# Attention with the keys on partitions, in a two-layer hybrid mixer

## The chip, the core and the metric

The kernel runs on one core of one Trainium2 chip. The metric is the time on the device in microseconds (us) of one execution, the lower the better. The core has TensorE (PE; its weight loads are shown as PEld), VectorE (DVE), ScalarE (ACT), GpSimd (POOL) and SyncE (SP), which run side by side and wait for one another by semaphores. TensorE writes to PSUM; VectorE and ScalarE read PSUM and SBUF; GpSimd reads SBUF only.

## What is computed

Two layers over 512 tokens of width 1024. A layer projects its normed input to a short convolution, an attention with three parts, a retention, a pooling and the gates of these four branches, merges them, projects, and adds a feed-forward part. The attention is what the change touches (the number of blocks chosen, 16, is not less than the 8 that there are, so the selected part is plain causal attention, and the window of 512 covers the sequence, so that part is causal too):

```
s_c = einsum('bsgjd,bngd->bgjsn', q, k_c)          # 31 compressed keys
p_c = masked_softmax(s_c, mask_c) * mask_c
o_cmp = einsum('bgjsn,bngd->bsgjd', p_c, v_c)
s = einsum('bgqjd,bgkd->bgjqk', q, k)              # twice: selected, window
p = softmax(where(k <= q, s, -1e30))
o_slc, o_win = einsum('bgjqk,bgkd->bqgjd', p, v)
g = sigmoid(zg)                                    # 3 gates for each token and head
o = g[0] * o_cmp + g[1] * o_slc + g[2] * o_win
```

There are 8 query heads of 64 channels in 2 groups (g); the 4 heads of a group (j) share one key and value head.

## The kernel before

Activations lie transposed: channels on partitions, 512 tokens along the row. All large products are projections of the tokens with weight tiles of 128 x 1024 that stream in through a ring of three buffers. Each weight tile is split in two parts (`w_hi` by ScalarE, `w_lo` by GpSimd) and so is each input; a chunk of 128 channels is three matmuls of 512 columns (`product`, the lines L1105 to L1107). A tile has eight chunks, so 24 matmuls, and accumulates in one of two PSUM banks `acc`. VectorE empties the bank (`take`, L648 for most tiles), and only then may TensorE start the tile after the next.

A layer runs in stages: A (12 tiles: keys, values, queries and gate logits of the attention), B (32 tiles: inputs of the retention, the convolution and the pooling), J (8 rounds of gates and branches), O, U and D (output and feed-forward). The side work (attention, retention, convolution, pooling) is laid into stage B by hand. A B tile is cut in quarters of six matmuls; there are 4 x 32 = 128 slots, and the table `SIDE` says what follows the quarter of each slot. Every engine walks the same table in the same order and does its own share of each entry, so one engine's order is as fixed as the other's. TensorE's share of an entry stands between two quarters of a projection: if it has to wait, the projection waits too.

The attention takes 64 units (query tile of 128 tokens, branch, head) in slots 4 to 71. Two heads of different groups go as a pair. `scores` (L1254): queries of one tile on partitions against the keys up to them, 64 rows of the array for each head, the two heads in the upper and lower half of the array. VectorE adds the causal mask and takes the row maximum in one pass (L821), ScalarE takes the exponent with the sum of the row (L511) and scales by gate over sum (L517), TensorE turns each 128 x 128 block of probabilities (`turn`, L1262), VectorE copies it out of PSUM (L840), and `values` (L1280) multiplies it with the values, the two heads in the left and right half of the array. The compressed keys go by four entries `cmp_scores` (L1241 on TensorE, L798 to L800 on VectorE) and `cmp_turn` (L1291). The retention follows in slots 68 to 127 (`ret_scores` L1304, `ret_values` L1314, `ret_var` L1321). The pooling's running sums (`mean`) are in the slots of tiles 14 to 16 of stage B, the convolution (`conv`) in those of tiles 7, 10 and 13. Near the end of stage A VectorE rotates the last queries (L688 to L692, the tile `qT`) and finishes the compressed keys (L776).

## Time and profile before

| | |
|---|---|
| three runs, us | 2168.34, 2176.33, 2175.61 |
| median, us | 2175.61 |
| profiled execution, span from first to last instruction, us | 2172.4 |
| mean granted TensorE clock in it | 0.984 |
| busy, us: PE, DVE, ACT, POOL | 2098.2, 1257.8, 659.7, 815.5 |

The span is what the profiled execution took from its first to its last instruction; the page gives no other time of it. Matmuls are pipelined and their records overlap, so a busy share near 100% only says that TensorE had something under way. What one costs is read from start to start. A record of a group of instructions gives its count and its mean duration; a row of the timeline gives the start, the time to the end of the last of the merged instructions, the engine, the line and the count. An fp32 matmul stands in the records as two instructions.

### The profile page before, as it was taken

The page shows a single profiled execution, that of the slowest core. Times are in us where ns is not written, and L with a number is a line of the kernel's source. Part 1 is how long each engine was busy: PE and PEld are TensorE (multiplying, and loading weights), DVE is VectorE, ACT ScalarE, POOL GpSimd, SP SyncE. Part 2 cuts the span into 40 slices and gives each one's busy share as a digit, 9 for nine tenths or more (in the row PEclk, how much of TensorE's full clock was granted, in tenths as well). Part 3 has the DMA queues.
Part 4 walks back from the last instruction along what each step waited for, and adds up shares of the span by engine and source line. Part 5 has one row for each costly group of instructions (what it writes and reads, how often), then busy time and mean ns, then how long its engine had stood idle before and what let it go on. Part 6 is the DMA issues. An engine that isn't in the chain of part 4 may idle for free.

```text
span 2172.4 us, 31302 instructions
## 1 busy us (share of the span) xinstructions
PE 2098.2 (97%) x9834; PEld 1648.3 (76%) x9834; DVE 1257.8 (58%) x1856; ACT 659.7 (30%) x961; POOL 815.5 (38%) x340
## 2 busy tenths in 40 slices
PE   6999989999999999999999999889999999999997
PEld 5766667788888788888877666667888887888885
DVE  8666776722224888872156668666222278888613
ACT  2244433233332222222223444223332323222222
POOL 3422122344444444435533211233444443444442
PEclk9999999999999999999999999999999999999998
DMA  5311122222222222223232111222222222222322
GB/s 182 106 54 49 42 71 79 78 97 97 97 97 97 89 96 97 97 79 125 97 119 88 55 41 50 68 92 79 97 96 97 97 97 92 96 95 97 105 99 104
DMA packets 57128, 194.86 MB, mean 90 GB/s; under 512 B 6864, under 2 KB 7248, under 8 KB 56912
## 3 DMA queue, kind: packets, MB, share of 16 engines
q1 hardware_dynamic: 52272, 186.14, 25.1%
q10 hardware_dynamic: 4768, 7.61, 1.4%
q8 instruction: 48, 0.79, 0.1%
q14 instruction: 40, 0.33, 0.0%
HBM read 186.64 MB, written 2.10 MB: 87 GB/s over the span
## 4 chain that ended last, share of the span: by engine, by line
issue 70%; POOL 24%; PE 5%; POOLq 1%; DVE 0%; DVEq 0%; ACT 0%
POOL w_lo L413 24%; PE acc L1105 2%; PE acc L1106 2%; PE acc L1107 2%; POOLq L409 0%; POOLq L411 0%; DVE x L1092 0%; DVE rstd L1089 0%; POOLq L413 0%; PE s L1408 0%; DVE x L1079 0%; ACT rstd L583 0%; DVE ssq L1007 0%; DVEq L179 0%; DVE xg_hi L615 0%
## 5 line engine op out<-in xcount | busy, mean ns | idle before, releaser
L413 POOL TENSOR_TENSOR w_lo<-w_raw,w_hi 128x1024 fp32r<-128x1024 f32 x336 | 815.3, 2427 | 1330.6 <-ACT w_hi L429 1319.8
L1105 PE MATMUL acc<-xg_hi,w_hi 128*128 128x512 f32 x1904 | 783.7, 412 | 17.7 <-DVE xg_lo L616 10.5
L1107 PE MATMUL acc<-xg_hi,w_lo 128*128 128x512 f32 x1904 | 750.1, 394 | 0.0
L1106 PE MATMUL acc<-xg_lo,w_hi 128*128 128x512 f32 x1904 | 749.2, 394 | 0.0
L429 ACT ACTIVATE w_hi<-w_raw 128x1024 fp32r<-128x1024 f32 x336 | 355.0, 1057 | 897.2 <-PE acc L1107 826.0
L1105 PEld LDWEIGHTS acc<-xg_hi,w_hi 128*128 128x128 f32 x1904 | 362.3, 190 | 130.9 <-issue 46.2
L1106 PEld LDWEIGHTS acc<-xg_lo,w_hi 128*128 128x128 f32 x1904 | 363.0, 191 | 76.7 <-issue 7.3
L1107 PEld LDWEIGHTS acc<-xg_hi,w_lo 128*128 128x128 f32 x1904 | 361.8, 190 | 78.1
L985 DVE TENSOR_TENSOR work<-acc,rstd 128x512 f32<-128x512 f32 x64 | 44.1, 690 | 254.7 <-PE acc L1107 254.5
L1105 PE MATMUL acc<-act_hi,w_hi 128*128 128x512 f32 x352 | 137.2, 390 | 0.4 <-POOL w_lo L413 0.4
L1107 PE MATMUL acc<-act_hi,w_lo 128*128 128x512 f32 x352 | 137.0, 389 | 0.0
L1106 PE MATMUL acc<-act_lo,w_hi 128*128 128x512 f32 x352 | 137.0, 389 | 0.0
L1079 DVE SCALAR_TENSOR_TENSOR x<-acc,x 128x512 f32 x16 | 11.1, 693 | 174.7 <-PE acc L1107 174.7
L1041 DVE TENSOR_TENSOR work<-work 128x512 f32<-128x512 f32 x44 | 105.6, 2399 | 1.5
L991 DVE SCALAR_TENSOR_TENSOR work<-work,acc 128x512 f32<-128x512 f32 x64 | 44.0, 688 | 105.4 <-PE acc L1107 105.4
L1105 PE MATMUL acc<-y_hi,w_hi 128*128 128x512 f32 x256 | 99.7, 389 | 0.0
L1107 PE MATMUL acc<-y_hi,w_lo 128*128 128x512 f32 x256 | 99.6, 389 | 0.0
L1106 PE MATMUL acc<-y_lo,w_hi 128*128 128x512 f32 x256 | 99.6, 389 | 0.0
L564 ACT ACTIVATE work<-work 128x512 f32<-128x512 f32 x44 | 27.8, 632 | 199.5 <-DVE work L1034 199.5
L1032 DVE TENSOR_SCALAR work<-work,vec 128x512 f32<-128x512 f32 x44 | 83.4, 1895 | 7.1 <-DVE work L1030 7.0
L1105 PEld LDWEIGHTS acc<-act_hi,w_hi 128*128 128x128 f32 x352 | 66.1, 188 | 14.8 <-POOL w_lo L413 1.2
L1107 PEld LDWEIGHTS acc<-act_hi,w_lo 128*128 128x128 f32 x352 | 66.1, 188 | 13.8
(190 smaller groups left out, 2205.5 us busy)
## 6 DMA issues: line engine op xcount, KB each, us to landing
w_raw<-weights_dram SPq DMA_DIRECT2D x339, 512.0 KB, 3.2
x<-xT_dram SPq DMA_DIRECT2D x8, 256.0 KB, 5.3
rot<-rq ACTq DMA_DIRECT2D x16, 128.0 KB
rot<-rk ACTq DMA_DIRECT2D x16, 128.0 KB
dec<-decay_dram ACTq DMA_DIRECT2D x8, 256.0 KB, 4.0
out_dram<-x SPq DMA_DIRECT2D x8, 256.0 KB, 2.2
con<-consts_dram SPq DMA_DIRECT2D x1, 1598.0 KB, 9.9
w1k<-w_dram SPq DMA_DIRECT2D x2, 512.0 KB, 9.3
```

The source lines that it names most:

```text
L413: nc.gpsimd.tensor_tensor(w_lo[:, k, :], w_raw[:, k, :], w_hi[:, k, :].bitcast(F32), ALU.subtract).then_inc(lo_ready, 1)
L429: nc.scalar.activation(w_hi[:, slot, :], w_raw[:, slot, :], ACT.Copy).then_inc(hi_ready, 1)
L564: nc.scalar.activation(work[:, 2, :], work[:, 1, :], ACT.Tanh, scale=0.5).then_inc(silu_ready, 1)
L985: ve.tensor_tensor(work[:, n, :], acc[n % 2][:, :], rstd[:, :], ALU.mult).then_inc(acc_free, 1)
L991: ve.scalar_tensor_tensor(out=work[:, n, :], in0=work[:, n, :], scalar=1.0, in1=acc[n % 2][:, :], op0=ALU.add, op1=ALU.mult).then_inc(acc_ ...
L1032: cf(ve.tensor_scalar(c, u, tap(2), None, ALU.mult))
L1041: cf(ve.tensor_tensor(t, t, v, ALU.mult))
L1079: ve.scalar_tensor_tensor(out=x_c, in0=a3, scalar=0.5, in1=x_c, op0=ALU.mult, op1=ALU.add).then_inc(acc_free, 1)
L1105: mm(tile, w_h, right_hi, start=first, stop=False)
L1106: mm(tile, w_h, right_lo, start=False, stop=False)
L1107: return mm(tile, w_l, right_hi, start=False, stop=last)
```

## The change

The scores are computed transposed, with the keys on partitions and the 512 queries along the row, so that the probabilities come out as `values` needs them. What a row maximum gave before comes now from a separate pass.

- `max` (16 entries a layer, slots 4 to 26): one-pass matmuls of rounded queries `q_r` and keys `k_r` with the queries on partitions, four heads' tiles in the four banks `s`; VectorE adds the causal mask in place and puts each row's maximum, negated, in a column of `table`. `cmp_max` does it for the compressed keys. `max_turn` (slot 30) turns the table, and ScalarE copies it to `shift`.
- `scores` (8 pairs of branch and head j, two visits each): for each of the four key tiles a one-pass matmul adds the row of `shift` to the bank, then the fp32 product follows. A visit takes key tiles 0 and 3, or 1 and 2, both groups: four banks. ScalarE takes the exponent from PSUM; GpSimd zeroes what lies above the diagonal (`affine_select`); `values` runs over up to 512 queries at once.
- `sums` (VectorE) adds the four key tiles of a pair, `sum` (TensorE) adds over partitions with a matrix of ones.
- `share` (VectorE, three times a layer): reciprocal of the denominators times the gates, split in two; `merge` (TensorE, 12 times): spreads a head's row over its 64 channels; VectorE multiplies and adds, and in the last branch splits the result into `y_hi`, `y_lo`.
- `half`, `mask_turn`, `gate` in slots 1 and 3: VectorE lays out the mask of the compressed keys and finishes the gates, TensorE turns and spreads them.
- The two banks `t` are gone; four banks `s` go round, with a semaphore each. The attention ends in slot 58, the retention stays in its slots. Stage A gets copies by ScalarE (`k_r`, `q_r`) and small ones by VectorE; GpSimd's loop over stage B is written out.

```diff
+MAX_SLOT = 4
+_n = 0
+for _br in range(2):
+    for _qi in range(QT):
+        for _jp in range(2):
+            SIDE[MAX_SLOT + 3 * _n // 2].append(("max", _br, _qi, _jp))
+            _n += 1
+for _qi in range(QT):
+    SIDE[MAX_SLOT + 6 * _qi + 5].append(("cmp_max", _qi))
+TURN_SLOT = MAX_SLOT + 3 * _n // 2 + 2
+SIDE[TURN_SLOT].append(("max_turn",))
+SIDE[TURN_SLOT + 1].append(("cmp_scores",))
+SIDE[TURN_SLOT + 3] += [("cmp_sum",), ("cmp_values",)]
+SIDE[TURN_SLOT + 4].append(("share", 0))
+PAIR_SLOT = [TURN_SLOT + 3 + 2 * _p + 4 * (_p // BC) for _p in range(PAIRS)]
+for _p in range(PAIRS):
+    SIDE[PAIR_SLOT[_p]].append(("scores", _p, 0))
+    SIDE[PAIR_SLOT[_p] + 1].append(("scores", _p, 1))
+for _p in range(PAIRS):
+    SIDE[PAIR_SLOT[_p] + 1].append(("values", _p, 0))
+    SIDE[PAIR_SLOT[_p] + 2] += [("values", _p, 1), ("sums", _p)]
+    SIDE[PAIR_SLOT[_p] + 3].append(("sum", _p))
+for _b in range(3):
+    if _b:
+        SIDE[PAIR_SLOT[BC * _b - 1] + 4].append(("share", _b))
+    for _j in range(BC):
+        _s = PAIR_SLOT[BC * _b - 1] + 6 if _b else TURN_SLOT + 7
+        SIDE[_s + _j // 2].append(("merge", _b, _j))
+ATTN_END = PAIR_SLOT[-1] + 8
...
-SIDE[2].append(("gate",))
+SIDE[1] += [("half",), ("mask_turn",)]
+SIDE[3].append(("gate",))
+assert ATTN_END < RET_SLOT[0]
...
+            zero = pool.to_reg(0.0)
+            def causal_part(L, p, v):
+                pool.wait_ge(con_ready, 16)
+                for k in VISITS[v]:
+                    s_freed(pool, L, ("scores", p, v, k, KV_GROUPS - 1))
+                    alone(pool)
+                    own = p_of(p, k)[:, :, 0:P]
+                    ins = nc.gpsimd.affine_select(own, own, [[0, KV_GROUPS], [1, P]], ALU.is_ge, zero, base=0, channel_multiplier=-1)
+                ins.then_inc(p_ready, 1)
...
+                            elif e[0] == "scores":
+                                p, v = e[1], e[2]
+                                if v == 0:
+                                    if p < 2:
+                                        act.wait_ge(pv_done, pv_count(L, ("cmp_sum",)))
+                                        act.wait_ge(s_done, s_use(L, ("cmp_values", BC - 1)))
+                                    else:
+                                        act.wait_ge(pv_done, pv_count(L, ("sum", p - 2)))
+                                if p:
+                                    act.wait_ge(v_made, v_count(L, ("sums", p - 1)))
+                                    act.wait_ge(pv_done, pv_count(L, ("values", p - 1, 1 if v else 0)))
+                                for k in VISITS[v]:
+                                    for g in range(KV_GROUPS):
+                                        use = (*e, k, g)
+                                        act.wait_ge(s_done, s_use(L, use))
+                                        free_s(nc.scalar.activation(p_of(p, k)[:, g, 0:S - k * P], s_of(use)[:, 0:S - k * P], ACT.Exp,
+                                                                    scale=DH ** -0.5), use)
...
+                then(ve.memset(table[:, :, :], 0.0))
...
+                def half(e):
+                    then(ve.tensor_copy(mask_t[:, :].rearrange("p (q j n) -> p q j n", q=QT, j=BC),
+                                        spread(C("cmp_mask", 1), [[NCMP, QT], [0, BC], [1, 32]])))
+                    dve.wait_ge(a_made, a_count(L, "gate"))
+                    v_end(ve.tensor_scalar(sc[:, 2, :], sc[:, 2, :], 1.0, 0.5, ALU.add, ALU.mult), e)
...
+                def max_(e):
+                    br, qi, jp = e[1:]
+                    w = (qi + 1) * P
+                    for j in (2 * jp, 2 * jp + 1):
+                        s_wait((*e, j, KV_GROUPS - 1))
+                        for g in range(KV_GROUPS):
+                            s = s_of((*e, j, g))[:, 0:w]
+                            at_ = 64 * g + BC * br + j
+                            alone(dve)
+                            ins = ve.tensor_tensor_reduce(s, s, C("causal", S)[:, S - w:S], -1.0, 3e38, ALU.add, ALU.min,
+                                                          table[:, qi, at_:at_ + 1])
+                            s_end(ins, (*e, j, g))
+                    s_freed(dve, L, (*e, 2 * jp + 1, KV_GROUPS - 1))
+                    dve.sem_inc(v_made, 1)
+                    made["v"] += 1
+                    assert V_MADE.index(e) + 1 == made["v"], e
...
+                def sums(e):
+                    p = e[1]
+                    dve.wait_ge(p_ready, p_ready_count(L, ("scores", p, 1)))
+                    dve.wait_ge(pv_done, pv_count(L, ("values", p, 0)))
+                    for k in (1, 2, 3):
+                        all_ = p_of(p, 0)[:, :, k * P:S]
+                        ins = ve.tensor_tensor(all_, all_, p_of(p, k), ALU.add)
+                        if k < 3:
+                            then(ins)
+                    v_end(ins, e)
+                def share(e):
+                    b = e[1]
+                    dve.wait_ge(pv_done, pv_count(L, ("sum", BC * b - 1) if b else ("cmp_sum",)))
+                    ve.reciprocal(recip[:, :], o_of(("den", b))[:, :]).then_inc(o_free[1], 1)
+                    o_freed(dve, L, ("den", b))
+                    then(ve.tensor_tensor(recip[:, :], recip[:, :], gates[:, :], ALU.mult))
+                    then(ve.tensor_copy(share_hi[:, :], recip[:, :]))
+                    v_end(ve.tensor_tensor(share_lo[:, :], recip[:, :], share_hi[:, :].bitcast(F32), ALU.subtract), e)
+                def merge(e):
+                    b, j = e[1:]
+                    s_wait(e)
+                    part, all_ = o_part[:, j, :], o_all[:, j, :]
+                    if b == 0:
+                        s_freed(dve, L, ("cmp_values", j))
+                        s_end(ve.tensor_tensor(all_, all_, s_of(e)[:, :], ALU.mult), e, wait=True)
+                        then(ve.memset(o_all[:, j, 0:BLOCK - 1], 0.0))
+                        return
+                    o_freed(dve, L, ("pair", BC * (b - 1) + j))
+                    s_end(ve.tensor_tensor(part, part, s_of(e)[:, :], ALU.mult), e, wait=True)
+                    v_end(ve.tensor_tensor(all_, all_, part, ALU.add), e, wait=(b == 2))
+                    if b == 2:
+                        split_y(1, j, all_)
...
+                def mask_turn(e):
+                    pe.wait_ge(v_made, v_count(L, ("half",)))
+                    b, = s_begin(e)
+                    last_wait()
+                    for qi in range(QT):
+                        ins = nc.tensor.transpose(b[:, qi * P:(qi + 1) * P], mask_t[:, qi * P:(qi + 1) * P], ident)
+                    ins.then_inc(s_done, 1)
...
+                def scores(e):
+                    p, v = e[1:]
+                    br, j = pair_of(p)
+                    uses = [(*e, k, g) for k in VISITS[v] for g in range(KV_GROUPS)]
+                    banks = s_begin(*uses)
+                    pe.wait_ge(const_made, 2 * L + 1)
+                    last_wait()
+                    at_ = BC * br + j
+                    for k in VISITS[v]:
+                        two = [(rows_of(g), banks[uses.index((*e, k, g))]) for g in range(KV_GROUPS)]
+                        for g, (r, b) in enumerate(two):
+                            mm(b[:, 0:S - k * P], spread(ident_r[r, 64 * g + at_:], [[0, P]]), shift[r, k * P:S], start=True, stop=False)
+                        for r, b in two:
+                            mm(b[:, 0:S - k * P], kT[r, br, k * P:(k + 1) * P], qT[r, j, k * P:S],
+                               start=False, stop=True).then_inc(s_done, 1)
+                def values(e):
+                    p, v = e[1:]
+                    br, j = pair_of(p)
+                    pe.wait_ge(p_ready, p_ready_count(L, ("scores", p, v)))
+                    if v == 0:
+                        o_free_before(pe, L, ("pair", p))
+                    last_wait()
+                    o = o_of(("pair", p))
+                    for k in VISITS[v]:
+                        for g in range(KV_GROUPS):
+                            d = rows_of(g)
+                            ins = mm(o[d, k * P:S], v_nat[:, br, k, d], p_of(p, k)[:, g, :], start=(k == 0), stop=(k == VISITS[1][1]))
+                    ins.then_inc(pv_done, 1)
+                def sum_(e):
+                    p = e[1]
+                    br, j = pair_of(p)
+                    pe.wait_ge(v_made, v_count(L, ("sums", p)))
+                    if j == 0:
+                        o_free_before(pe, L, ("den", br + 1))
+                    last_wait()
+                    den = o_of(("den", br + 1))
+                    own = ones_at[:, 16 - 16 * (j % 2):48 - 16 * (j % 2)]
+                    for g in range(KV_GROUPS):
+                        c = 64 * g + 32 * (j // 2)
+                        ins = mm(den[c:c + 32, :], own, p_of(p, 0)[:, g, :], start=(j % 2 == 0), stop=(j % 2 == 1), skip_group_check=True)
+                    ins.then_inc(pv_done, 1)
+                def merge(e):
+                    b, j = e[1:]
+                    pe.wait_ge(v_made, v_count(L, ("share", b)))
+                    pe.wait_ge(const_made, 2 * L + 2)
+                    bank_, = s_begin(e)
+                    last_wait()
+                    own = pick[:, b, j, :]
+                    mm(bank_[:, :], own, share_hi[:, :], start=True, stop=False)
+                    mm(bank_[:, :], own, share_lo[:, :], start=False, stop=True).then_inc(s_done, 1)
```

The order of VectorE at the end of stage A. First before, from the emptying of the gate logits (the first L648) to the first tile of stage B (the last):

```order
-L648 TENSOR_TENSOR sc<-acc,rstd 128x512
-L649 REGISTER_ALU
-L688 TENSOR_TENSOR rot<-rot,con 128x512
-L690 TENSOR_TENSOR qT<-qT,con 128x512
-L601 REGISTER_ALU
-L692 TENSOR_TENSOR qT<-qT,rot 128x512
-L776 TENSOR_TENSOR kc<-kc,kc_rot 128x31
-L777 REGISTER_ALU
-L778 COPY small<-acc 128x2
-L653 REGISTER_ALU
-L784 TENSOR_SCALAR gates<-s 128x96
```

Now, from the last rotation of the queries (L841) on:

```order
+L841 TENSOR_TENSOR qT<-qT,rot 128x512
+L929 TENSOR_TENSOR kc<-kc,kc_rot 128x31
+L757 REGISTER_ALU
+L930 COPY kc<-kc 128x1
+L757 REGISTER_ALU
+L931 CAST kc_r<-kc 128x32
+L932 MEMSET table 128x512
+L757 REGISTER_ALU
+L933 REGISTER_ALU
+L934 COPY small<-acc 128x2
+L939 COPY mask_t<-con 128x512
```

`L939` and the scaling that follows it (`L942`) are `half`, for which `mask_turn` on TensorE waits in slot 1; before, TensorE waited for nothing of VectorE's in that slot.

VectorE in the slots 57 and 58 (TensorE's tile 14 of stage B). Before, an excerpt between two emptyings of `acc`: maxima, reciprocals and copies of turned probabilities, and the pooling (L946).

```order
-L946 TENSOR_TENSOR sc<-sc 128x510
-L601 REGISTER_ALU
-L653 REGISTER_ALU
-L821 ISA pr_odd,small<-s,con 128x512
-L821 ISA small 128x1
-L653 REGISTER_ALU
-L821 ISA pr_odd,small<-s,con 128x512
-L821 ISA small 128x1
-L829 REGISTER_ALU
-L830 RECIPROCAL small<-small 128x2
```

Now, one of the four heads' last merges of that tile, with what precedes the next:

```order
+L1021 TENSOR_TENSOR o_part<-o_part,s 128x512
+L377 REGISTER_ALU
+L1022 TENSOR_TENSOR o_all<-o_all,o_part 128x512
+L824 ISA
+L1062 CAST y_hi_56<-o_all 128x512
+L757 REGISTER_ALU
+L1063 TENSOR_TENSOR y_lo_60<-o_all,y_hi_56 128x512
+L757 REGISTER_ALU
+L812 REGISTER_ALU
+L391 REGISTER_ALU
```

Four times these four instructions, and `share` ahead of them, stand now between the emptying of tile 13 and that of tile 14.

TensorE in one slot. Before, a pair of units between two quarters (values, then the turn of two heads):

```order
-L1280 MATMUL o<-pT,v_nat 64x128 x2
-L1258 REGISTER_ALU
-L1153 REGISTER_ALU
-L1262 MATMUL t<-con,pr_odd 128x128
-L1258 REGISTER_ALU
-L1153 REGISTER_ALU
-L1262 MATMUL t<-con,pr_odd 128x128
```

Now, the second visit of a pair with the sum of the pair before and the first values:

```order
+L1495 MATMUL s<-shift,ident_r 128x384 x2
+L1497 MATMUL s<-qT,kT 128x384 x2
+L1495 MATMUL s<-shift,ident_r 128x256 x2
+L1497 MATMUL s<-qT,kT 128x256 x2
+L1519 REGISTER_ALU
+L386 REGISTER_ALU
+L1527 MATMUL o<-p_zero_104,small 32x512 x2
+L386 REGISTER_ALU
+L1512 MATMUL o<-p_zero_105,v_nat 64x512 x2
+L1512 MATMUL o<-p_three,v_nat 64x128 x2
```

The turns are gone, the matmuls are fewer and wider, and a one-pass matmul with `shift` stands ahead of each pair of scores.

## Rows read from the trace of the kernel before

**Rows 1.** The page: busy time, share of the span and instructions of each engine.

```profile
PE 2098.2 (97%) x9834; PEld 1648.3 (76%) x9834; DVE 1257.8 (58%) x1856; ACT 659.7 (30%) x961; POOL 815.5 (38%) x340
```

**Rows 2.** Windows: stretch, its length, each engine's busy time, granted clock, DMA.

```profile
95.30:305.19 209.89, 205.61 (x1215) 138.39 (x1214) 140.06 (x380) 90.04 (x214) 45.15 (x19) 0.96 0.17 55
...
505.00:595.00 90.00, 90.00 (x399) 74.57 (x398) 25.72 (x38) 27.86 (x30) 39.11 (x17) 1.00 0.29 99
```

**Rows 3.** Groups by form of TensorE in 95.3 to 305.19: count, busy, mean ns.

```profile
L1107 PE MATMUL acc<-xg_hi,w_lo 128*128 128x512 f32 x142 | 57.5, 405 | 0.0
```

**Rows 4.** Timeline of TensorE, values, turns and scores of query tile 3.

```profile
255.64 1.09 PE L1280 MATMUL o<-pT,v_nat 128*64 128x128 f32 x16
256.87 1.25 PE L1262 MATMUL t<-con,pr_odd 128*128 128x128 f32 x8
...
258.20 0.39 PE L1106 MATMUL acc<-xg_lo,w_hi 128*128 128x512 f32 x1
...
259.12 0.40 PE L1107 MATMUL acc<-xg_hi,w_lo 128*128 128x512 f32 x1
259.44 1.13 PE L1254 MATMUL s<-kT,qT 64*128 64x512 f32 x4
260.50 0.50 PE L1105 MATMUL acc<-xg_hi,w_hi 128*128 128x512 f32 x1
260.84 0.39 PE L1106 MATMUL acc<-xg_lo,w_hi 128*128 128x512 f32 x1
```

**Rows 5.** Timeline of TensorE, scores of query tile 0.

```profile
107.67 0.49 PE L1254 MATMUL s<-kT,qT 64*128 64x128 f32 x4
108.09 0.50 PE L1105 MATMUL acc<-xg_hi,w_hi 128*128 128x512 f32 x1
```

**Rows 6.** Timeline of TensorE, one of the four `cmp_scores` and what follows.

```profile
182.20 1.87 PE L1241 MATMUL s<-kc,qT 64*128 64x31 f32 x13
...
187.54 0.63 PE L1106 MATMUL acc<-xg_lo,w_hi 128*128 128x512 f32 x1
187.97 0.63 PE L1107 MATMUL acc<-xg_hi,w_lo 128*128 128x512 f32 x1
```

**Rows 7.** Timeline of TensorE, an fp32 matmul on the full array.

```profile
335.60 1.02 PE L1330 MATMUL s<-pool_early,sc 128*128 128x512 f32 x2
...
336.70 0.40 PE L1106 MATMUL acc<-xg_lo,w_hi 128*128 128x512 f32 x1
```

**Rows 8.** Timeline of VectorE and GpSimd at the end of stage A.

```profile
91.90 0.47 PE L1105 MATMUL acc<-xg_hi,w_hi 128*128 128x512 f32 x1 [0.76 <-DVE sc L648]
...
92.20 5.33 POOL L413 TENSOR_TENSOR w_lo<-w_raw,w_hi 128x1024 fp32r<-128x1024 f32 x2 [3.61 <-ACT w_hi L429]
...
92.40 2.90 DVE L690 TENSOR_TENSOR qT<-qT,con 128x512 f32<-128x512 f32 x1
...
95.33 2.75 DVE L692 TENSOR_TENSOR qT<-qT,rot 128x512 f32<-128x512 f32 x1
...
98.00 0.18 DVE L776 TENSOR_TENSOR kc<-kc,kc_rot 128x31 f32<-128x31 f32 x1
```

**Rows 9.** Timeline of VectorE, two row maxima of 512 keys.

```profile
262.63 0.69 DVE L821 CUSTOM_DVE_ANT_0 pr_odd<-s,con 128x512 f32<-128x512 f32 x1 [0.28 <-DVE sc L946]
263.25 0.08 DVE L821 DVE_READ_ACCUMULATOR2_ANT small<- 128x1 f32 x1
```

**Rows 10.** Groups by form of VectorE, ScalarE and GpSimd, whole span.

```profile
L679 DVE RECIPROCAL rstd<-rstd 128x512 f32<-128x512 f32 x4 | 13.4, 3353 | 6.7 <-ACT rstd L435 6.6
L1048 DVE TENSOR_TENSOR act_lo<-work,act_hi 128x512 f32 x42 | 29.1, 693 | 5.2
L1047 DVE CAST act_hi<-work 128x512 f32 x42 | 18.0, 427 | 10.0 <-DVE work L1041 10.0
L511 ACT ACTIVATE pr<-pr,small 128x512 f32<-128x512 f32 x16 | 11.4, 716 | 20.5 <-DVE small L821 20.5
L413 POOL TENSOR_TENSOR w_lo<-w_raw,w_hi 128x1024 fp32r<-128x1024 f32 x336 | 815.3, 2427 | 1330.6 <-ACT w_hi L429 1319.8
```

More of the change, by code:

```diff
@@ L129 @@
 SEQUENCE = [_e for _slot in SIDE for _e in _slot]
[L132 to L135 removed]
+NS = 4
+S_USES = ["sumsq1", "hid_k", "v_slc", "hid_v", "kc", "v_win", "vc", "kc_swap"]
+S_BY = ["v"] * len(S_USES)
 for _e in SEQUENCE:
[L137 to L140 removed]
@@ L141 @@
-assert len(S_USES) % 2 == 0 and len(T_USES) % 2 == 0
+    _made = []
+    if _e[0] == "max":
+        _made = [(*_e, _j, _g) for _j in (2 * _e[3], 2 * _e[3] + 1) for _g in range(KV_GROUPS)]
+    if _e[0] in ("cmp_max", "cmp_scores"):
+        _made = [(*_e, _g) for _g in range(KV_GROUPS)]
+    if _e[0] == "scores":
+        _made = [(*_e, _k, _g) for _k in VISITS[_e[2]] for _g in range(KV_GROUPS)]
+    if _e[0] == "cmp_values":
+        _made = [(*_e, _j) for _j in range(BC)]
+    if _e[0] in ("mask_turn", "gate", "max_turn", "merge", "ret_scores", "ret_turn", "ret_var", "pool"):
+        _made = [_e]
@@ L145 @@
+G_MADE = []
 for _slot in SIDE:
     for _e in _slot:
-        if _e[0] in ("cmp_scores", "scores", "ret_gate", "ret_var") or _e[0] == "ret_values" and _e[2] == QT - 1:
+        if _e[0] in ("ret_gate", "ret_var") or _e[0] == "ret_values" and _e[2] == QT - 1:
             A_MADE.append(_e)
-        if _e[0] == "scale":
-            A_MADE += [_e, ("scale", _e[1] + 1)]
-        if _e[0] in ("cmp_scores", "cmp_scale", "scale"):
+        if _e[0] == "cmp_scores":
+            A_MADE.append(_e)
+        if _e[0] == "scores":
+            G_MADE.append(_e)
+        if _e[0] in ("half", "max", "cmp_max", "sums", "share") or _e[0] == "merge" and _e[1]:
@@ L157 @@
 V_MADE.append("branches")
-PV_MADE = [_x for _e in SEQUENCE for _x in ([_e, ("values", _e[1] + 1)] if _e[0] == "values" else [_e] if _e[0] == "ret_values" else [])]
-OUTS = QT + RH
+PV_MADE = [_e for _e in SEQUENCE if _e[0] in ("cmp_sum", "values", "sum", "ret_values")]
 def _columns(parts):
@@ L953, in mean @@
                               ("u", g), wait=True)
-                steps = {"gate": gate, "cmp_scores": cmp_scores, "scores": scores, "turn": turn, "values": values,
-                         "cmp_turn": cmp_turn, "cmp_scale": cmp_scale, "scale": scale, "ret_scores": ret_scores,
+                steps = {"half": half, "gate": gate, "max": max_, "cmp_max": cmp_max, "cmp_scores": cmp_scores,
+                         "sums": sums, "share": share, "merge": merge, "ret_scores": ret_scores,
                          "ret_turn": ret_turn, "ret_gate": ret_gate, "ret_var": ret_var,
@@ L1327, in pool @@
                     pe.wait_ge(v_made, v_count(L, ("u", g)))
-                    b = s_begin(e)
+                    b, = s_begin(e)
                     last_wait()
                     mm(b[:, :], sc[:, 3, g * P:(g + 1) * P], pooled[g], start=True, stop=True).then_inc(s_done, 1)
-                steps = {"gate": gate, "cmp_scores": cmp_scores, "scores": scores, "turn": turn, "values": values,
-                         "cmp_turn": cmp_turn, "ret_scores": ret_scores, "ret_values": ret_values,
+                steps = {"gate": gate, "mask_turn": mask_turn, "max": max_, "cmp_max": cmp_max, "max_turn": max_turn,
+                         "cmp_scores": cmp_scores, "cmp_sum": cmp_sum, "cmp_values": cmp_values, "scores": scores,
+                         "values": values, "sum": sum_, "merge": merge, "ret_scores": ret_scores, "ret_values": ret_values,
                          "ret_turn": ret_turn, "ret_var": ret_var, "pool": pool}
```

562 lines of the change are left out of this document (298 added, 264 removed).

## The prediction, made before the changed kernel was run

> **What bounds the kernel now.** I read the page first: TensorE is busy 97% of the span, the next engine 58% [rows 1]. In the dense stages that means a product every 90.0/399 = 0.226 us (the stretch 505 to 595, [rows 2]), so only a saving on TensorE, or a wait put into its stream, can move the time. Then the windows of the attention: 209.9 us in layer 0 [rows 2], with 142 chunks of three products [rows 3]. Beside side work a product takes (259.12 - 258.20)/4 = 0.230 us [rows 4]; 426 x 0.230 = 98.0. So 111.9 us are side work, of which 4.6 are the start of the retention (2432 columns at 0.87 us for 512, below, and one turn of 0.5). The attention costs TensorE 107.3 us a layer. VectorE is busy 140 of 210 us there, and TensorE hardly waits for it: the balance could tip.
>
> **What TensorE's pieces cost.** From the timeline, start to start. Scores of two heads, 512 keys: 259.44 to 260.50 for two passes of fp32, 0.53 a pass; with 128 keys 107.67 to 108.09, 0.21 a pass [rows 4, 5]. So a pass with the array in two halves is about 0.105 + 0.425 N/512, both halves in it at once. From the product before to the one after it is 1.72 us; less 1.06 and two products, 0.20 for going in and out; I take 0.22. An fp32 matmul on the full array is 336.70 - 335.60 - 0.23 = 0.87 [rows 7], 0.43 a pass, while a one-pass product of 512 takes 0.226. The one-pass matmuls on half the array are not in the trace: from 0.105 + 0.213 N/512 (half the stream, 0.32 at 512) to the fp32 pass (0.53). I take the lower, nearest in kind to the products.
>
> The change a layer then, in us of TensorE:
> - `max`: 4 x (2 x (0.32 + 0.265 + 0.21 + 0.16) + 4 x 0.22) = 11.2 (up to 15.5 by the other end); `cmp_max` 4 x (4 x 0.11 + 0.22) = 2.6.
> - `scores`, 8 pairs: fp32 2 x (0.53 + 0.425 + 0.32 + 0.21) = 2.97, shift 0.955, two visits 0.44: 8 x 4.37 = 34.9.
> - `values`: 2 x (0.43 + 0.32 + 0.21 + 0.11) + 0.44 = 2.6, x 8 = 20.6. Sixteen instructions of 128 took 1.23 before [rows 4], so wide ones save only the entries.
> - `sum` 8 x 1.07 = 8.6, `cmp_sum` 1.1, `merge` 24 products 5.5, `gate` 0.9, two turns 1.1.
> - `cmp_scores` and `cmp_values` use small tiles (64 rows by 32 columns, 32 by 64) that the trace does not show. If all eight run together, 2.4 and 1.4; if only two, as in rows 4, 8.7 and 3.6, and one by one 6.9 for the second. I take 3 and 2.
>
> Together 91.5, a gain of 15.8 against 107.3. Gone with the turns (0.11 for each of 160 blocks, 8 in about 1.0 [rows 4]) are the four `cmp_scores`: 16 instructions at 0.11, after which products ran at 0.43 (187.54 to 187.97) and not 0.23 us [rows 6], the lower of TensorE's two clock levels (1.2 for 2.4 GHz).
>
> On the small tiles the Trainium skill speaks ("TensorE: Matmul & The Clock Gate", Part 3): tiles at different row and column positions work at the same time, and sixteen of them were measured at 10.6 times one. By that the two entries cost 3.8 in place of 5. The same skill ("TensorEngine Tiling (Array Packing)", Key Properties) says that a change of the tiling mode drains the array; the 0.20 us above agree, and the new kernel changes mode more often than the 0.22 a visit allow, by which the sum would be 2 us a layer higher.
>
> **What TensorE has to wait for, a layer.**
> (a) `half`, slot 1. VectorE gets to L776 at 98.00 [rows 8]. Then come the compressed keys and their copies 0.5, the memset of `table` 0.5, the pad 0.15, the mask's copy 0.7, the gates 0.5: 100.4. TensorE started the tile at 91.90 and is through slot 1 after 12 products, 94.8. Wait: 5.5. Nothing hides it, for the slot before had no such wait.
> (b) The maxima, slots 4 to 27. A row maximum of 512 follows the last after 0.62 [rows 9], of 128 after some 0.23. The next `max` needs all four banks: 0.6 until the first scores are there, 4 x 0.62, so 3.1, against 0.86 + 1.38 on TensorE when it comes a slot later, 3.6 when two. Sums over the stretch: VectorE 26.9 (maxima) + 8 (handing over) + 16.8 (six emptyings, two rotations, `cmp_max`, the retention's turn, one multiply) = 51.7; TensorE 24 x 1.38 + 14.3 = 47.4. At least 4.3; the load is uneven (query tiles 2 and 3), 6.5.
> (c) From the table to the first exponents: 1.0.
> (d) The pairs. TensorE has 2 x 1.38 + 4.37 + 2.6 + 1.07 = 10.8 a pair. The ring is: second visit's scores, first bank after 1.5; ScalarE's four exponents 2.0 (below 0.72 each [rows 10], less for narrow ones); GpSimd's select 0.7; VectorE's `sums` of 768, 512 and 256 elements 2.3 (0.69 for 512 [rows 10]); the first exponents of the next pair 1.9. That leaves TensorE 1 us in each pair. The select is not in the trace: 0.6 at the rate of L413 (2.43 for 1024 [rows 10]), up to 2.4 as one such instruction. With interference 3.0 a layer.
> (e) `share` and `merge` after the first four pairs: the merges' banks are freed by VectorE, which comes from a share of 5.4 (reciprocal 3.35, two two-input passes 0.69, one cast 0.43, semaphores [rows 10]): 2.3.
> (f) The last `share`: 5.4 against three quarters, 4.1: 1.3.
> (g) The emptying of tile 14. From the last `sum` VectorE has share 5.4, convolution 0.7, emptying 0.7, pooling 0.9, four merges of 2.7 (0.69 + 0.69 + 0.43 + 0.69 and semaphores), pooling 1.8, and the emptying 0.7: 21.0. TensorE has nine quarters and eight products, 14.2, with (f) 15.5, and may not begin tile 16 before. 5.5; VectorE's passes with two SBUF inputs also take long while GpSimd is in its own (2.90 and 2.75 for 0.69, beside 5.33 of L413 [rows 8, 10]), which adds 2: 7.5.
> (h) Two waits over 5 us, each followed, as in rows 6, by some 3 us at the lower level: 3.0.
>
> Sum 30.1. On (g) the Trainium skill ("GPSIMD Engine Reference", Specifications) says that GpSimd shares its SBUF interfaces with VectorE's instructions of two SBUF inputs; the trace agrees, 2.90 for 0.69, and by the rule the eight selects of 0.7 beside `sums` count too, another 1 to 2 us a layer.
>
> **The sum.** 30.1 - 15.8 = 14.3 a layer, 28.6 for two. The profiled execution's span is 2172.4, so 2201.0; the median of the runs is 3.2 above it: 2204. A difference under 0.5% (11 us) can't be told from none here.
>
> **Rivals.**
> - VectorE keeps up (ends on the other side). Place: slots 55 to 63 and 4 to 27. For it: only two-thirds busy before [rows 2], and the pT copies (0.69 each) are gone. Against: (b) and (g) are chains in a fixed order, where an average does not help. Price: without (b), (e), (f), (g) and half of (d) and (h), 20.6 of the 30.1 go: 9.5 - 15.8 = -6.3 a layer, 2163. Deciding point: whether VectorE needs under 15 us from the last `sum` to the emptying of tile 14.
> - Small tiles one after the other: 8.7 + 6.9 for 5, and one-pass matmuls at the fp32 pace (4.3 + 7.6 more): up to +22 a layer; the first alone is +10.6, 2225. For it: the trace shows two halves at once, never eight.
> - GpSimd's selects take 2.4 us: the ring is 3.4 longer, less the 1 us spare; 2 to 2.4 a pair, 16 to 19 a layer, 2238. For it: an unseen instruction. Against: it has a quarter of L413's elements and one input.
> - The one-by-one terms cancel: (a) real but (g) and (b) half: 2186, about the edge of no change.
>
> **Chances.** The forecast, 2188 to 2220, 0.48; VectorE keeps up 0.17; small tiles 0.13; slow selects 0.12; cancelling 0.10. Faster by over 0.5% (under 2164.7) needs the first rival nearly whole and some more: 0.13. Within 0.5%: the rest of it and most of the last, 0.14. Slower: 0.73. Range 2162 to 2240, from the first rival to the slow selects.
>
> **What would show it.** Right: a wait of over 4 us of TensorE for the scaled gates in slot 1 (L942 before the turn of the mask); one of over 5 us before tile 16 behind an emptying; maxima of VectorE back to back in query tiles 2 and 3; attention stretch of some 91 us of side work plus these waits; a clock lower after each long wait; stages A, J to D unchanged. Wrong: pairs with a period far from 10.8 us (above 12 speaks for the selects), `cmp_scores` over 8 us (small tiles), or an idle VectorE in slots 57 to 63 (first rival).

## The result, and the profile after

The change makes the kernel slower: 2216.3 us median (2209.8 to 2218.0) against 2174.4, a ratio of 1.0198 with a 95% interval of 1.0179 to 1.0217. Forecast were 2204, in a range of 2162 to 2240. The profiled execution has a span of 2215.1 us.

The page's first line, after (its counterpart is [rows 1]):

```profile
PE 2083.4 (94%) x9382; PEld 1621.0 (73%) x9382; DVE 1267.1 (57%) x1694; ACT 589.7 (27%) x745; POOL 847.6 (38%) x406
```

TensorE is busy 15 us less and idle 58 us more. VectorE's total is hardly more than before; it is its place that counts. A window of the attention in layer 0, with the columns of [rows 2]:

```profile
94.80:309.00 214.20, 181.24 (x916) 112.50 (x915) 134.63 (x275) 50.71 (x101) 54.46 (x50) 0.93 0.15 50
```

Both kernels have the same 7920 products, so I compare the starts of the same product. From the 240th to the 720th (tile 10 of stage A to the end of tile 18 of stage B in layer 0) it is 225.3 us before and 246.6 after, 21.2 more; layer 1 loses 19.2. In the stages from J to D the difference moves by 0.6 us in layer 0 and 0.1 in layer 1. Nearly all of it lies in the attention.

**Slot 1.** VectorE and TensorE after, from the last rotation on (start, time to the end, engine, line; in brackets the idle time and what ended it):

```profile
95.62 2.82 DVE L839 TENSOR_TENSOR qT<-qT,con 128x512 f32<-128x512 f32 x1
98.48 0.69 DVE L841 TENSOR_TENSOR qT<-qT,rot 128x512 f32<-128x512 f32 x1
...
101.31 0.43 DVE L942 TENSOR_SCALAR sc<-sc 128x512 f32<-128x512 f32 x1 [0.48 <-DVE mask_t L939]
101.79 1.11 PE L1403 MATMUL s<-con,mask_t 128*128 128x128 f32 x4 [6.38 <-DVE sc L942]
```

This is the wait (a), 6.4 us.

**The maxima.** TensorE's `max` entries of query tiles 2 and 3, and the first of the second branch:

```profile
120.76 0.62 PE L1419 MATMUL s<-k_r,q_r 64*128 64x384 f32 x4
124.38 0.62 PE L1419 MATMUL s<-k_r,q_r 64*128 64x384 f32 x4 [1.41 <-DVE table L959]
129.21 0.73 PE L1419 MATMUL s<-k_r,q_r 64*128 64x512 f32 x4 [1.26 <-DVE table L959]
133.10 0.73 PE L1419 MATMUL s<-k_r,q_r 64*128 64x512 f32 x4 [1.57 <-DVE table L959]
136.22 0.62 PE L1430 MATMUL s<-kc_r,q_r 64*128 64x32 f32 x8 [0.80 <-DVE table L959]
142.02 0.44 PE L1419 MATMUL s<-k_r,q_r 64*128 64x128 f32 x4 [3.11 <-DVE rv L1043]
```

All but the first wait for VectorE. The last one, itself narrow, waits longest, for the retention's multiplication (`L1043`) that stands behind the wide maxima in VectorE's order. From 122.2 to 143.8 VectorE has no gap over 0.3 us.

**The last branch.** The waits of slots 54 to 64 after:

```profile
PE acc L1270 <- DVE sc L807: 7.5, 1, 7.5
...
PE s L1538 <- DVE share_lo L1008: 2.8, 1, 2.8
```

These are (g) and (f). VectorE in that stretch, an excerpt, and then GpSimd:

```profile
284.95 2.25 DVE L1006 TENSOR_TENSOR recip<-recip,gates 128x512 f32<-128x512 f32 x1
...
296.37 2.27 DVE L1110 COPY sc<-sc 128x2 f32<-128x2 f32 x1
...
302.38 0.69 DVE L1021 TENSOR_TENSOR o_part<-o_part,s 128x512 f32<-128x512 f32 x1 [0.21 <-DVE y_lo L1063]
303.10 1.82 DVE L1022 TENSOR_TENSOR o_all<-o_all,o_part 128x512 f32<-128x512 f32 x1
```

```profile
284.28 2.37 POOL L481 TENSOR_TENSOR w_lo<-w_raw,w_hi 128x1024 fp32r<-128x1024 f32 x1 [8.68 <-ACT w_hi L526]
296.22 2.39 POOL L481 TENSOR_TENSOR w_lo<-w_raw,w_hi 128x1024 fp32r<-128x1024 f32 x1 [9.58 <-ACT w_hi L526]
301.74 2.63 POOL L481 TENSOR_TENSOR w_lo<-w_raw,w_hi 128x1024 fp32r<-128x1024 f32 x1 [3.13 <-ACT w_hi L526]
```

The copy of two elements a partition takes 2.27 us. It starts 0.15 us after GpSimd's instruction and ends at 298.64, when that one has ended (298.61). The pass at 302.38 reads PSUM and SBUF and is not held up in the middle of GpSimd's third; the next one, with two SBUF inputs, starts at 303.10, and takes 1.82 us for its usual 0.69; it ends 0.55 us after GpSimd.

### The profile page after: what moved, and what is told of

It is laid out like the page before. It is cut to its first block, busy times and chain, and to the rows that moved or that the text cites. A ratio compares the mean times of both kernels' runs of the same rounds, so it can differ in the third digit from the quotient of the medians.

```text
span 2215.1 us, 29282 instructions
## 1 busy us (share of the span) xinstructions
PE 2083.4 (94%) x9382; PEld 1621.0 (73%) x9382; DVE 1267.1 (57%) x1694; ACT 589.7 (27%) x745; POOL 847.6 (38%) x406
## 4 chain that ended last, share of the span: by engine, by line
PE 54%; issue 26%; POOL 10%; DVE 8%; DMA 1%; ACTq 0%; ACT 0%; POOLq 0%; DVEq 0%; SPq 0%
PE acc L1270 16%; PE acc L1272 15%; PE acc L1271 15%; POOL w_lo L481 10%; PE o L1512 2%; PE s L1497 2%; DVE s L959 1%; PE s L1495 1%; PE o L1527 1%; PE s L1419 1%; DVE recip L1004 0%; PE s L1551 0%; PE o L1561 0%; DVE ssq L796 0%; DVE xg_lo L772 0%
## 5 line engine op out<-in xcount | busy, mean ns | idle before, releaser
(231 smaller groups left out, 2123.4 us busy)
```

## The experiments

Medians in us. The ratio is to the kernel before on the same chip, with its 95% interval. 256 of the 1024 columns of a weight tile are a "quarter".

| run | us | ratio |
|---|---|---|
| the change | 2216.3 | 1.0198 (1.0179 to 1.0217) |
| e1_half_late | 2204.2 | 1.0144 (1.0125 to 1.0164) |
| e2_merge_spread | 2213.5 | 1.0192 (1.0166 to 1.0217) |
| e3_max_even | 2213.1 | 1.0182 (1.0161 to 1.0203) |
| e4_narrow_max | 2188.8 | 1.0074 (1.0055 to 1.0094) |
| e6_light_vector | 2175.9 | 1.0018 (1.0007 to 1.0029) |
| e7_merge_late | 2214.7 | 1.0194 (1.0176 to 1.0212) |
| e8_short_lo | 2159.5 | 0.9934 (0.9910 to 0.9957) |
| e9_combo | 2204.0 | 1.0147 (1.0130 to 1.0164) |
| e10_quarter_lo | 2180.1 | 1.0052 (1.0034 to 1.0070) |
| e11_quarter_combo | 2163.1 | 0.9965 (0.9948 to 0.9982) |
| e12_before_quarter | 2145.9 | 0.9899 (0.9861 to 0.9937) |
| e13_no_waits | 2123.4 | 0.9787 (0.9752 to 0.9822) |

The 2 to 3 us by which e2_merge_spread, e3_max_even and e7_merge_late lie under the change can't be told from none.

**Half late.**

```diff
-SIDE[1] += [("half",), ("mask_turn",)]
-SIDE[3].append(("gate",))
+SIDE[6] += [("half",)]
+SIDE[9] += [("mask_turn",)]
+SIDE[12].append(("gate",))
```

> VectorE's half in slot 6, the turn of the mask in slot 9, the gates in slot 12, and not in slots 1, 1 and 3. Theory (the wait in slot 1 is a loss of its own, because VectorE has room before the wide maxima): the 6.5 us wait and the 1.8 us at the lower clock behind it go in each layer, 2216.3 - 16.6 = 2200. Rival (VectorE is the bound from slot 4 on, so the wait only comes later, at the maxima): at least half comes back there, 2208 or more.

12 us less, between the two. The wait in slot 1 is gone, but another stood behind it. TensorE, in the run with half late:

```profile
101.09 0.47 PE L1271 MATMUL acc<-xg_hi,w_hi 128*128 128x512 f32 x1 [1.96 <-DVE small L935]
```

`L935` gives back the bank of the pad tile, which VectorE does after the last rotation and the memset of `table`; my step (a) had not seen it, since the wait for `half` covered it.

**The last merges spread.**

```diff
-        SIDE[_s + _j // 2].append(("merge", _b, _j))
+        SIDE[_s + 2 + 2 * _j if _b == 2 else _s + _j // 2].append(("merge", _b, _j))
```

> The last branch's four merges in slots 59, 61, 63, 65 and not two in 57 and two in 58, so that VectorE empties tile 14 ahead of three of them. Theory (four merges in a row hold up the emptying): the wait of 7.7 us before tile 16, 2.8 us at the first merge and 4.2 us at the lower clock behind them go, 14.7 a layer, 2216.3 - 29.4 = 2187. Rival (VectorE simply has too much work between slots 54 and 68, whatever the order): the wait moves to tile 17 or to the retention's first scores, and less than half is gained, 2202 or more.

The rival holds, 3 us. TensorE's waits from 283 to 330 in this run:

```profile
PE acc L1270 <- DVE sc L807: 9.4, 3, 7.1
PE o L1561 <- DVE pr L1035: 2.7, 1, 2.7
```

That is 12 us where the change has 10, in other places, the long wait now before tile 17.

**The maxima evenly.**

```diff
-            SIDE[MAX_SLOT + 3 * _n // 2].append(("max", _br, _qi, _jp))
+            SIDE[MAX_SLOT + 12 * _br + (0, 1, 2, 3, 4, 6, 8, 10)[2 * _qi + _jp]].append(("max", _br, _qi, _jp))
```

> The 16 maxima in the same 24 slots, but one slot for each maximum of query tiles 0 and 1 and two for each of tiles 2 and 3 (before: one and a half for each). Theory (the waits in the maxima come from the uneven width): VectorE's 2.4 and 2.9 us for a wide entry then stand beside 3.5 us of TensorE, and of the 14.6 us a layer some 8 go: 2200. Rival (VectorE's total, 52 us against 47, is what counts): under 3 us a layer go, 2210 or more.

3 us by the medians: the rival. By the profile 4.8 us go in layer 0 and hardly any in layer 1.

**Narrow maxima.**

```diff
-ins = ve.tensor_tensor_reduce(s, s, C("causal", S)[:, S - w:S], -1.0, ...
+ins = ve.tensor_tensor_reduce(s[:, w - 64:w], s[:, w - 64:w], C("causal", 64), -1.0, ...
```

> VectorE takes each maximum over 64 columns instead of 128 to 512 (left out: the other columns; the exponents have a small scale so that they stay finite). TensorE's work is unchanged. Theory (TensorE waits in slots 4 to 27 for the maxima themselves): nearly all of the 14.6 us a layer go, 2216.3 - 29 = 2187. Rival (it waits for the emptyings and rotations that stand between them, held up by GpSimd): under 7 us a layer go, 2202 or more.

27.5 us less: what TensorE waits for there is VectorE's time over wide rows. In layer 0 the entries `max` and `cmp_max` cost TensorE some 29.7 us in the change (waits and slower products with them, without the turn of `rv`) and 15.9 here. Of the 10.9 us of waits at these entries 1.0 is left.

**Light VectorE.**

```diff
+(maxima over 16 columns, sums over 8 of each part)
-ve.reciprocal(recip[:, :], o_of(("den", b))[:, :]).then_inc(o_free[1], 1)
+ve.reciprocal(recip[:, 0:16], o_of(("den", b))[:, 0:16]).then_inc(o_free[1], 1)
-then(ve.tensor_tensor(recip[:, :], recip[:, :], gates[:, :], ALU.mult))
+then(ve.tensor_tensor(recip[:, 0:16], recip[:, 0:16], gates[:, 0:16], ALU.mult))
-then(ve.tensor_copy(share_hi[:, :], recip[:, :]))
+then(ve.tensor_copy(share_hi[:, :], gates[:, :]))
-v_end(ve.tensor_tensor(share_lo[:, :], recip[:, :], share_hi[:, :].bitcast(F32), ALU.subtract), e)
+v_end(ve.tensor_copy(share_lo[:, :], gates[:, :]), e)
```

> VectorE's own passes of the attention cut to 16 columns: maxima, sums, and in share the reciprocal and the product (left out: the other columns; small scale of the exponents, as with the narrow maxima). The merges stay whole, TensorE's work is unchanged. Theory (TensorE's work is some 13 to 16 us a layer less than before, and VectorE makes all waits but the one in slot 1, 6.5 + 1.8): waits of some 22 us and the lower clock behind them, 5 us, go in each layer, 2216 - 54 = 2162, faster than before. Rival (the new matmuls with their changes of mode cost TensorE more than read from the pieces, as much as before): 2174 or more.

2176, at the rival's number, though not for its reason, as e13_no_waits shows: before tile 16 TensorE still waits 9.6 us, although `share` is 4 to 5 us shorter. In this run three passes of VectorE in that stretch take 2.6, 2.5 and 2.5 us for 0.69 and 0.43.

**The last merges late.**

```diff
-        SIDE[_s + _j // 2].append(("merge", _b, _j))
+        SIDE[(58, 68, 70, 71)[_j] if _b == 2 else _s + _j // 2].append(("merge", _b, _j))
```

> The last branch's merges in slots 58, 68, 70, 71: three of them behind the pooling's tiles 14 to 16 and not among them. Theory (VectorE is the bound from slot 55 to 67 with 37 us of work in a row, and only taking work out of that stretch helps; 8.1 us leave it): of the 2.8 + 7.7 us of waits and 4.2 us at the lower clock 10 to 14 a layer go, 2188 to 2196. Rival (the bound simply follows, because the retention's start in slots 68 to 75 has no room on VectorE): the wait comes at the rotations or the retention's scores, under 5 us a layer are gained, 2206 or more.

2 us. The wait went on to the retention. TensorE's waits from 283 to 330 in this run:

```profile
PE o L1561 <- DVE pr L1035: 8.2, 3, 7.0
PE acc L1270 <- DVE sc L807: 2.2, 2, 1.7
PE s L1538 <- DVE share_lo L1008: 1.5, 1, 1.5
```

**GpSimd's split short.**

```diff
-nc.gpsimd.tensor_tensor(w_lo[:, slot, :], w_raw[:, slot, :], w_hi[:, slot, :].bitcast(F32), ...
+nc.gpsimd.tensor_tensor(w_lo[:, slot, 0:P], w_raw[:, slot, 0:P], w_hi[:, slot, 0:P].bitcast(F32), ...
```

> GpSimd's split w_lo covers 128 of 1024 columns for all tiles of stage B (left out: the rest, old values stand there). VectorE's work is unchanged. Theory (six passes of VectorE with two SBUF inputs a layer take 7.9 us more than their 0.69 because GpSimd is in its own, and they stand in stretches where VectorE is the bound): some 5 us a layer go, in the maxima and before tile 16, 2206. Rival (those delays lie where VectorE has time anyway): 2214 or more.

57 us less, where the theory had 10. VectorE's program is the same. Groups of VectorE from 93 to 310 us, in the change (engine, form, count, busy, mean ns):

```profile
L1006 DVE TENSOR_TENSOR recip<-recip,gates 128x512 f32<-128x512 f32 x3 | 5.2, 1729 | 0.1
...
L841 DVE TENSOR_TENSOR rq<-rq,rot 128x512 f32<-128x512 f32 x1 | 2.6, 2601 | 0.1
L1110 DVE COPY sc<-sc 128x2 f32<-128x2 f32 x2 | 2.4, 1218 | 0.1
L841 DVE TENSOR_TENSOR rk<-rk,rot 128x512 f32<-128x512 f32 x1 | 2.0, 1981 | 0.1
```

and with the split short:

```profile
L846 DVE TENSOR_TENSOR rk<-rk,rot 128x512 f32<-128x512 f32 x1 | 0.7, 692 | 0.1
...
L846 DVE TENSOR_TENSOR rq<-rq,rot 128x512 f32<-128x512 f32 x1 | 0.7, 691 | 0.1
...
L1115 DVE COPY sc<-sc 128x2 f32<-128x2 f32 x3 | 0.5, 169 | 0.1
```

No pass in it is held up by over 0.4 us. In the change nine are between 93 and 310 us, together 14.1 us; the kernel before has six, 11.3 us, in the same window. From the 240th to the 720th product the run takes 231.1 us, 15.5 less than the change, and over the retention's next 240 products 13.4 less (76.5 for 89.9). In layer 1 it is 11.7 and 12.4. So about half of the gain lies in the retention, which the change did not touch. TensorE's waits at the maxima, in the change and then with the split short (us in total, times, longest):

```profile
PE s L1419 <- DVE table L959: 7.0, 7, 1.7
...
PE s L1419 <- DVE rv L1043: 3.1, 1, 3.1
```

```profile
PE s L1424 <- DVE table L964: 5.3, 6, 1.7
...
PE s L1424 <- DVE rv L1048: 1.8, 1, 1.8
```

**Four edits of order together.**

```diff
+(the edits of e1_half_late, e3_max_even and e7_merge_late, and)
 take(10, sc[:, 2, :])
+dve.wait_ge(halves, 1 + L * (2 * GROUPS) + 24)
+ve.tensor_copy(pad_out, acc[1][:, 0:2]).then_inc(acc_free, 1)
```

> Four edits of order alone: half and its turns late, the release of the pad tile's bank ahead of the last rotation (TensorE waited 2.1 us for it in the run with half late), the even maxima, the merges late. Theory (the gains lie in different stretches and add up): 8 + 2 + 12 = 22 us a layer, 2172, the same as before. Rival (VectorE stays the bound of the maxima, and what is gained ahead of them comes back there, as half of it may have): 2185 or more.

2204, no better than half late alone: with VectorE's load as it is, the other three edits of order bring nothing.

**GpSimd's instruction in quarters.**

```diff
+for k in range(4):
+    c = slice(k * CH * P // 4, (k + 1) * CH * P // 4)
+    ins = nc.gpsimd.tensor_tensor(w_lo[:, slot, c], w_raw[:, slot, c], w_hi[:, slot, c].bitcast(F32), ALU.subtract)
+ins.then_inc(lo_ready, 1)
```

> Each of GpSimd's w_lo instructions cut in four of 256 columns; the same work. Theory (a pass of VectorE between SBUF and SBUF can't run while one instruction of GpSimd runs, and gets in between two; with the short split all such long passes were gone and 57 us with them): no pass of VectorE waits longer than some 0.7 us instead of up to 2.1, about two thirds of 57 us go: 2180. Rival (GpSimd's instructions in a row hold VectorE off as one long one does, or their starts cost as much): 2210 or more.

2180, as the theory says, with GpSimd doing the same work. VectorE and GpSimd beside one another in this run:

```profile
285.37 0.84 DVE L1064 CAST y_hi<-o_all 128x512 fp32r<-128x512 f32 x1
...
286.25 1.11 DVE L1065 TENSOR_TENSOR y_lo<-o_all,y_hi 128x512 fp32r<-128x512 f32 x1
...
287.39 0.58 DVE L1112 COPY sc<-sc 128x2 f32<-128x2 f32 x1
```

```profile
L483 POOL TENSOR_TENSOR w_lo<-w_raw,w_hi 128x256 fp32r<-128x256 f32 x74 | 58.2, 819 | 95.7 <-ACT w_hi L528 95.7
```

VectorE gets in between two quarters: 1.1 us in place of up to 2.8. A quarter takes 0.82 us, four of them 3.3 for one of 2.4. The waits are less, not gone: of the 57 us with the short split 36 are had by the medians, 32 by the ratios. The select instructions of GpSimd are not cut.

**Quarters and the order.** The same with half late, the pad's bank early and the even maxima.

> The same, with half and its turns late, the release of the pad tile's bank ahead of the last rotation and the even maxima (the merges where the change has them). Theory (with VectorE undisturbed, the order at the start is what is left of the loss, and the wait for half, 6.5 us a layer undisturbed less, no longer comes back at the maxima): another 4 to 6 us a layer, 2170, the level of the kernel before. Rival (VectorE stays the bound of the maxima): within 4 us of the run with quarters alone.

2163, 17 us under the quarters alone, where the same edits of order with long instructions gave 12 (e9_combo). In layer 0 the waits at the maxima are 3.5 us here, for 8.4 with the quarters alone, and 2.2 more at the gates' matmul (`L1398`), which now stands among them. The wait before tile 16 is 9.2 us in both runs. This is the fastest form of the change that leaves nothing out.

**Quarters in the kernel before.** The same edit there.

> The kernel before with GpSimd's w_lo instructions cut in four. Theory (the same passes were delayed there, 9.2 us a layer in the attention, but TensorE did not wait for them; in the retention it did, 9 us a layer): 12 to 18 us less, 2157. Rival (nothing waits for VectorE in that kernel): 2170 or more.

2146: 22 us less by the ratio, 14 to 30 with its interval, where 12 to 18 were expected. The places are others than expected: in the profiled execution 8.8 us go in layer 0's stretch from the 240th to the 720th product (7.0 in layer 1), where nothing was expected, and 5.8 (4.4) in the retention's next 240 products, where 9 were. It is the fastest of the complete kernels, 1.0% under the kernel before and 0.8% under the best form of the change. The page's first line of this run:

```profile
PE 2080.0 (97%) x9834; PEld 1638.8 (77%) x9834; DVE 1121.2 (52%) x1856; ACT 664.5 (31%) x961; POOL 1093.0 (51%) x1348
```

VectorE is busy 137 us less than in [rows 1] with the same instructions: that much of its busy time, at least, was waiting.

This run is also the measure for what GpSimd has to do with the loss. With quarters in both kernels the change takes 2180.1 us against 2145.9, 34 us more, where it was 42; the stretch takes 238.2 us against 216.5 in layer 0 and 234.9 against 218.0 in layer 1. (The profiled execution of the kernel before with quarters was its fastest, 2138.3 us, so the stretches make the distance look rather large.) Most of the loss stays when both kernels have their instructions in quarters.

**No waits.**

> The light VectorE, the short split of GpSimd (both with the columns left out as before), half late and the pad's bank released early, together. TensorE's work is that of the change. Theory (with the waits out of the way the attention's stretch shows TensorE's saving, 15.8 us a layer in my sum): from the 240th to the 720th product 225.3 - 14 = 209 to 213 us, against 225.3 of the kernel before and 246.6 of the change; the whole, with 9 us a layer in the retention: 2130. Rival (the changes of mode cost what the wide matmuls save): 222 us or more in that stretch, 2155 or more.

Its edits are those of e6_light_vector, e8_short_lo, half late and the pad's bank early. From the 240th to the 720th product it takes 212.3 us, in the theory's 209 to 213, and the whole takes 2123. The waits that remain there add up to 10.2 us, the two largest groups being:

```profile
PE acc L1276 <- DVE sc L813: 5.5, 2, 4.7
PE s L1501 <- ACT o_all L650: 2.4, 1, 2.4
```

## Why the prediction held, and its terms

The direction and the mechanism were right: TensorE saves work, and gives back more in waits for VectorE. That the forecast of 2204 came within 12 us is in part luck: two sizes were off and partly cancelled. The stretch of 240 to 720 gives them. Without the 10.2 us of waits that stay in e13_no_waits, and the 2.0 us that nine products at 0.43 us cost it there, TensorE's own time is 212.3 - 10.2 - 2.0 = 200.1; the change is 246.6 - 200.1 = 46.5 above it, where my terms (a) to (h) had 30.1, and the kernel before 25.2, where my gain was 15.8. 25.2 - 46.5 = -21.3, against -14.3. The gain, as I had forecast it and as it is measured here, holds what the kernel before itself loses: 4.6 us of waits and some 4 us of products at 0.43 us. The matmul work alone is some 16 us less.

| term, us a layer | forecast | measured in layer 0 |
|---|---|---|
| gain of TensorE | 15.8 | 25.2 |
| (a) half | 5.5 | 6.4 |
| (b) maxima | 6.5 | 14 (29.7 less 15.6 in e13_no_waits), of which 10.9 are waits |
| (c) to the first scores | 1.0 | 2.4 |
| (d) pairs | 3.0 | 0 |
| (e) share and merge 1 | 2.3 | 2.3 |
| (f) last share | 1.3 | 2.8 |
| (g) before tile 16 | 7.5 | 7.5 |
| (h) lower clock | 3.0 | 8.9, of which 3.4 are in (b) |

Some 5 of the 46.5 us stand in no row. All waits of the stretch add up to 33.7 us.

- **The gain.** A pair's entries cost TensorE 7.1 us, not 8.0: the visit with values 3.07, the one with values and sum 4.01. I had charged the 0.105 of [rows 5] to each pass; in the trace it is paid on entering the mode, and a second fp32 pass of 512 follows after 0.42. Nothing of the 2 us for changes of mode that I had held possible shows. Eight pairs at 0.9 and the small tiles at 1.8 make 9.0 of the 9.4 us by which the gain was larger. The small tiles, a rival, came out the other way. `cmp_scores` and `cmp_values` after:

```profile
177.73 1.09 PE L1453 MATMUL s<-shift,con 64*32 64x512 f32 x16
178.61 1.06 PE L1457 MATMUL s<-qT,kc 64*32 64x512 f32 x16
...
183.56 1.11 PE L1479 MATMUL s<-cmp_p,vc 31*64 31x512 f32 x16
```

  Sixteen records of 512 columns, two passes of eight tiles, are done in 0.9 to 1.1 us, so all eight tiles run together: 3.2 for the two entries, not 5. The Trainium skill, "TensorE: Matmul & The Clock Gate", Part 3, has tiles at different rows and columns work at once, and by it I had 3.8 for the two; the trace agrees that they do, with 3.2.
- **(a)** is right by its size, but it holds the hindrance too: with the split short the wait for `half` is 1.9 us, for 6.4. Ahead of `half` VectorE's passes `L837` and `L839` take 2.4 and 2.8 us for 0.69 in the change.
- **(b) is the term that was most off.** I had set the sums of the whole stretch against each other, 51.7 for VectorE and 47.4 for TensorE, and added 2.2 for the unevenness: 6.5 of waits, and 10.9 were measured. Two rotations there were held up by GpSimd (the two `L841` above, 3.2 us too long), and with the split short the waits at the maxima are 7.9 (5.3 and 1.8 in the lines above, and 0.8 for `cmp_max`): most of what I had missed is this hindrance. e4_narrow_max shows that the maxima's width is the cause of the waits. That VectorE's idle time at the narrow maxima can't be lent to the wide ones, because the four banks allow only little advance, is my reading and not shown: in e3_max_even the order by width alone took 4.8 us off layer 0 and nothing off layer 1.
- **(d) is nothing.** The pairs follow each other every 9.8 us (257.72 to 267.51), on TensorE alone. GpSimd's selects, the rival of slow selects, take 0.40 to 0.48 us, but for a few that take up to 0.9.
- **(g)** is right by its sum, and its reason is wider than I had put it. From the last `sum` to the emptying I had 21 us and 2 of hindrance; the trace has 26.3 (281.56 to 307.84), of which 4.8 are hindrance, and TensorE's own way there was longer too, by (f) and the lower clock. In e6_light_vector the share's 4 to 5 us went, three collisions came, and the wait was 9.6.
- **(h)** I had put at two windows. There were five of note: 1.8 us after slot 1, 1.0 and 2.4 in the maxima (the second behind a wait of only 1.7), 1.0 after (f) and 2.7 after (g), where twelve products ran at 0.43 us. [rows 6] show the level; I had counted only waits of over 5 us.
- **VectorE keeps up**, the rival on the other side, had its deciding point at 15 us from the last `sum` to the emptying of tile 14. It was 26.3. Even with 8.1 us of merges taken out the bound went along (e7_merge_late).

Two sums of the rivals were off as well. One-pass matmuls with `shift` at the fp32 pace add 8 x (1.485 - 0.955) = 4.2 us a layer and not 7.6, and halving (b) and (g) alone gives 2190 and not 2186. Neither changes the forecast.

What the prediction hardly had is how much of VectorE's time GpSimd takes: 2 us in (g) and a part of the 3.0 in (d). With GpSimd's instructions short, 15.5 us of the change's stretch go. This is not what makes the change slower, though. The kernel before has 11.3 us of the same hindrance in that window, and gains 8.8 us by quarters where the change gains 8.4. So the change's loss stands mainly on VectorE's own work in TensorE's chain (maximum, table, shift, scores, sums, share, merge), and GpSimd's hindrance is a loss of its own that both kernels have. This is shown for the quarters; the kernel before was not run with the split short. Why it gains 8.8 us with only 4.6 us of waits in that stretch is in part the clock (the granted clock over it is 0.96 before and 0.99 with quarters), and what each single collision costs TensorE stays open.

## What to carry to other kernels

- Moving work off the bound engine by giving another engine a place in its chain is to be priced by that engine's load in each stretch of a few slots, not by its share of the span. Here its share fell short of 60% in both kernels, and the sum over the 24 slots of the maxima gave 6.5 us of waits where 10.9 were measured.
- Before reordering the side work, look for passes of VectorE that take three times their usual time, and at what GpSimd does then. Cutting GpSimd's long instructions in four took some 1% off the kernel before, more than any reordering took off the change.
- Where two kinds of fix are at hand (order, load), test the load first: with VectorE out of time, four edits of order gave 12 us, and three of them 17 once GpSimd's hindrance was less.
- A fix found on the changed kernel is to be put into the kernel before too, before it is counted for the change: the quarters took 36 us off the one and 26 off the other.

## What the runs showed of the hardware

- A pass of VectorE with two SBUF inputs waits for the whole of a GpSimd `tensor_tensor` under way, and so do casts and, for the most part, copies from SBUF to SBUF: 2.27 us for a copy of 128x2 that takes 0.17. A copy of 128x1 did not wait (0.15 us at 423.61 in the change, GpSimd's instruction from 423.08 to 425.49). Passes with an input in PSUM, and the maxima (PSUM and SBUF), were not held up, and neither was the retention's reciprocal from SBUF to SBUF (1.75 us, its usual time, from 365.89 in the change, with GpSimd's instruction from 365.19 to 367.58). Between two instructions of GpSimd in a row VectorE gets in. The Trainium skill, "SBUF — State Buffer", section "SBUF: two separate sides", says that VectorE and GpSimd have a pair of ports in common, and that whichever starts first has it for the whole instruction, against instructions of VectorE with two SBUF inputs or in a mode that uses two ports. The trace agrees for the first kind, 2.82 for 0.69 us; that the copy and the casts run in such a mode no run here shows.
- Eight small tiles of fp32 (64 by 32, or 31 by 64) run at once: 16 records of 512 columns in 0.9 to 1.1 us.
- A one-pass matmul of two heads on half the array takes 0.33 us for 512 columns, 0.28 for 384 and 0.16 for 128; I had 0.32, 0.265 and 0.16 from the nearest rows.
